# Ten pairs of gate blocks with seven block products for eight on half the contraction

## The diff under test

In each layer five pairs of neighbouring gate blocks (attention 2 and 3; conv 0 and 1, 2 and 3; retention 0 and 1, 2 and 3) take half of their contraction, chunks 0 and 1, as a product of 2x2 by 2x2 blocks: two token tiles, two chunks, two column blocks. It is done with seven block products and sums of weights and activations (Winograd's form of Strassen's method). The other half, chunks 2 and 3, is multiplied as before, in units placed between the products. Each block product has two units of six matmuls. VectorE adds raw chunks in place (`chunk_sum`), the sums of activations (`form_work`) are made once a layer, ScalarE and VectorE move and subtract partial results (`pair_copy`, `pair_rest_of`), and the eviction of a paired gate is an addition on VectorE and then a sigmoid on ScalarE. There are five raw slots for four, each chunk with a slot picked by last use; `post_gain` shares memory with `v_sb` and `q_sb`, and `prodT` with `probsT`. The order of blocks stays. Work between splits is placed by the count of matmuls ahead of it (`unit_after`), plus four units.

```diff
-RAW_SLOTS = 4
+RAW_SLOTS = 5
...
+PAIRED_GATES = {"attention": (2,), "conv": (0, 2), "retention": (0, 2)}
...
+PRODUCTS = {"p1": ((0, 0), None), "q5": ((0, 0), (1, 0)), "p6": ((0, 0), (1, 1)), "p7": ((1, 0), (1, 1)),
+            "q3": ((1, 1), None), "p2": ((0, 1), None), "q4": ((0, 0), (0, 1))}
+PAIR_ORDER = ("p1", 0, "q5", 0, "p6", 0, "p7", 0, "q3", 1, "p2", 1, "q4", 1, 1)
+PAIR_CHUNK_ORDER = ((0, 0), (1, 0), (0, 2), (1, 1), (0, 3), (1, 2), (0, 1), (1, 3))
+SUM_AFTER = {"q5": "p1", "p6": "q5", "p7": "p6", "q4": "p2"}
+def layer_units():
+    units, n = [], 0
+    while n < NBLOCKS:
+        if n in PAIRS:
+            at = [2 * CHUNK, 2 * CHUNK]
+            for step in PAIR_ORDER:
+                if step in PRODUCTS:
+                    units += [(step, n, part) for part in range(CHUNK // HALF)]
+                else:
+                    units.append(("half", n + step, at[step]))
+                    at[step] += HALF
+            n += 2
+        else:
+            units += [("half", n, k) for k in range(0, BLOCKS[n][2], HALF)]
+            n += 1
+    return units
...
+def raw_slots():
+    free_at, held, out = [None] * RAW_SLOTS, [0] * RAW_SLOTS, {}
+    for l in range(DEPTH):
+        for i in range(CHUNKS):
+            s = min(range(RAW_SLOTS), key=lambda s: (free_at[s] is not None, free_at[s] or (0, 0), s))
+            out[l, i] = s, held[s], free_at[s]
+            free_at[s] = l, LAST_USE[l, i]
+            held[s] += 1
+    return out
...
+def unit_after(n, at):
+    return next(h for h in range(HALVES) if STARTS[h] >= STARTS[FIRST_HALF[n]] + TILES * at)
...
+FORMS = {"p6": 0, "q3": 1, "p7": 2, "q5": 3}
+FORM_STEPS = ("whole", "sums", "lead", "trail")
+FORMS_FROM = 2 * B
+PAIR_COPY_DUE = {UNIT_AT[kind, n, 1] + AHEAD: (kind, n) for n in PAIRS for kind in ("p1", "p6", "p7")}
+PAIR_REST_DUE = {UNIT_AT[kind, n, 1] + AHEAD + 1: (kind, n) for n in PAIRS for kind in ("p6", "p7")}
+SUM_DUE = {UNIT_AT[before, n, 1]: (kind, n) for n in PAIRS for kind, before in SUM_AFTER.items()}
...
+        vq_sb = sb("vq_sb", [P, 2, TILES, COLS])
+        v_sb, q_sb = vq_sb[:, 0], vq_sb[:, 1]
+        post_gain = vq_sb[:, :, :, :].rearrange("p a t c -> p (a t c)")
...
-        prodT = sb("prodT", [P, HPB, 2 + SEQ])
         probs = sb("probs", [P, HPB, 3 * P])
         probsT = sb("probsT", [P, HPB, 3 * P])
+        prodT = probsT[:, :, 0:2 + SEQ]
+        sh_lead = sb("sh_lead", [P, len(FORMS), CHUNK, P], F32R)
+        sh_trail = sb("sh_trail", [P, len(FORMS), CHUNK, P], F32R)
...
+            def product(l, h, what, n, part):
+                slot = (l * HALVES + h) % SPLIT_SLOTS
+                p_step, q_step, again = STEP["pair", "p1", n], STEP["pair", "q5", n], False
+                if part == 0:
+                    if what == "p1":
+                        pe.wait_ge(*side_bank_free(l, p_step))
+                    elif what == "q5":
+                        pe.wait_ge(*side_bank_free(l, q_step))
+                        pe.wait_ge(form_trail, TILES * (l + 1))
+                    elif what in ("p6", "p7"):
+                        pe.wait_ge(pair_copied, 2 * pair_no(l, n) + 1 + (what == "p7"))
+                    elif what == "q3":
+                        pe.wait_ge(*bank_free(l, n + 1))
+                pe.wait_ge(*split_done(l, h))
+                if what in ("p1", "p6", "p7"):
+                    acc, again = side(l, p_step), what != "p1"
+                elif what == "q5":
+                    acc = side(l, q_step)
+                else:
+                    acc = {"q3": bank(n + 1, 0), "p2": bank(n, 0), "q4": bank(n, 1)}[what]
+                for i in range(HALF):
+                    k = HALF * part + i
+                    if what in FORMS:
+                        lead, trail = sh_lead[:, FORMS[what], k, :], sh_trail[:, FORMS[what], k, :]
+                    else:
+                        k_of, t = {"p1": (k, 0), "p2": (CHUNK + k, 0), "q4": (CHUNK + k, 1)}[what]
+                        lead, trail = hT_lead[:, k_of, tok(t)], hT_trail[:, k_of, tok(t)]
+                    wl = w_lead[:, slot, i * COLS:(i + 1) * COLS]
+                    wt = w_trail[:, slot, i * COLS:(i + 1) * COLS]
+                    opens = k == 0 and what in ("p1", "q5", "q3")
+                    closes = k == CHUNK - 1 and what != "q3"
+                    pe.matmul(acc[:, :], lead, wl, start=opens, stop=False, skip_group_check=again)
+                    pe.matmul(acc[:, :], lead, wt, start=False, stop=False, skip_group_check=again)
+                    last = pe.matmul(acc[:, :], trail, wl, start=False, stop=closes, skip_group_check=again)
+                last.then_inc(half_done, 1)
...
+                elif kind == "gate" and n in PAIR_OF:
+                    act.wait_ge(*moved_out(l, n))
+                    for t in range(TILES):
+                        cols = slice(COLS * j, COLS * (j + 1))
+                        act.activation(gates[:, t, cols], gates[:, t, cols], ACT.Sigmoid,
+                                       scale=x_rstd[:, t:t + 1]).then_inc(gate_ready, 1)
...
+            def pair_copy(l, what, n):
+                mixer, j = BLOCKS[n][3][1], BLOCKS[n][3][3]
+                t, col = {"p1": (0, j), "p6": (0, j + 1), "p7": (1, j)}[what]
+                act.wait_ge(*done_product(l, what, n))
+                if what == "p1" and MIXERS.index(mixer) == 1:
+                    for i in range(2):
+                        act.wait_ge(*moved_out(l, branch_block(MIXERS[0], j + i)))
+                elif what == "p1" and mixer == MIXERS[0] and j == 0 and l > 0:
+                    act.wait_ge(residual_out, l * (16 * OUT_BLOCKS))
+                elif what == "p1" and MIXERS.index(mixer) == 2:
+                    act.wait_ge(*merged_tiles(l, TILES * (j + 2)))
+                dst = gates[:, t, COLS * col:COLS * (col + 1)]
+                step = STEP["pair", "p1", n]
+                copied = act.activation(dst, side(l, step)[:, :], ACT.Copy)
+                if what == "p7":
+                    copied.then_inc(drained[bank_no(l, step)], 1)
+                else:
+                    copied.then_inc(pair_copied, 1)
+            def form_lead_of(l):
+                act.wait_ge(form_summed, 5 * (l + 1))
+                for t in range(TILES):
+                    act.activation(sh_lead[:, 2 * t:2 * t + 2], forms[:, 2 * t:2 * t + 2], ACT.Copy).then_inc(form_lead, 1)
...
+            def chunk_sum(l, what, n):
+                into, added = [CHUNK_LIST.index((n + i, c)) for i, c in PRODUCTS[what]]
+                dst = raw[:, SLOT_OF[l, into][0], :]
+                dve.wait_ge(*split_done(l, UNIT_AT[SUM_AFTER[what], n, CHUNK // HALF - 1]))
+                dve.wait_ge(*chunk_landed(l, into))
+                dve.wait_ge(*chunk_landed(l, added))
+                dve.tensor_tensor(dst, dst, raw[:, SLOT_OF[l, added][0], :], ALU.add).then_inc(summed, 1)
+            def pair_rest_of(l, what, n):
+                j, p_step, q_step = BLOCKS[n][3][3], STEP["pair", "p1", n], STEP["pair", "q5", n]
+                t, col = {"p6": (0, j + 1), "p7": (1, j)}[what]
+                if what == "p6":
+                    dve.wait_ge(*done_product(l, "q5", n))
+                    dve.wait_ge(pair_copied, 2 * pair_no(l, n) + 2)
+                else:
+                    dve.wait_ge(*step_drained(l, p_step))
+                rest = dve.tensor_tensor(gates[:, t, COLS * (j + 1):COLS * (j + 2)], side(l, q_step)[:, :],
+                                         gates[:, t, COLS * col:COLS * (col + 1)], ALU.subtract)
+                if what == "p6":
+                    rest.then_inc(pair_rest, 1)
+                else:
+                    rest.then_inc(drained[bank_no(l, q_step)], 1)
+            def form_work(l, what):
+                f11, f12, f21, f22 = [forms[:, f] for f in range(len(FORMS))]
+                if what == "whole":
+                    for t in range(TILES):
+                        k = slice(0, 2 * CHUNK)
+                        dve.tensor_tensor(forms[:, 2 * t:2 * t + 2].rearrange("p f k s -> p (f k) s"),
+                                          hT_lead[:, k, tok(t)].bitcast(F32), hT_trail[:, k, tok(t)].bitcast(F32),
+                                          ALU.add).then_inc(form_summed, 1)
+                elif what == "sums":
+                    dve.wait_ge(form_summed, 5 * l + 2)
+                    dve.tensor_tensor(f22, f21, f22, ALU.subtract).then_inc(form_summed, 1)
+                    dve.tensor_tensor(f21, f11, f21, ALU.subtract)
+                    dve.wait_ge(form_summed, 5 * l + 3)
+                    dve.tensor_tensor(f11, f22, f11, ALU.subtract).then_inc(form_summed, 1)
+                    dve.wait_ge(form_summed, 5 * l + 4)
+                    dve.tensor_tensor(f12, f12, f11, ALU.add).then_inc(form_summed, 1)
+                elif what == "trail":
+                    for t in range(TILES):
+                        dve.wait_ge(form_lead, TILES * l + t + 1)
```

(120 more changed lines are left out.)

159 lines of the change are left out of this document (92 added, 67 removed).

## What the kernel has to compute

```python
def hybrid_layer(x, pre_g, post_g, w_in, conv_w, conv_b, w_branch_a, w_branch_c, w_branch_r, w_out):
    h = rms_norm(x, pre_g)
    proj = h @ w_in
...
    o_a = dilated_mixture_attn(ah(q_a), ah(k_a), ah(v_a)).reshape(B, S, ATTN_WIDTH).astype(x.dtype)
    o_a = o_a * jax.nn.silu(z_a)
    o_c = b_c * causal_short_conv(c_c * u_c, conv_w, conv_b) * jax.nn.silu(z_c)
...
    o_r = retention(rh(q_r), rh(k_r), rh(v_r)).reshape(B, S, RET_WIDTH).astype(x.dtype)
    o_r = o_r * jax.nn.silu(z_r)
    merged = (jax.nn.sigmoid(g_a) * (o_a @ w_branch_a)
              + jax.nn.sigmoid(g_c) * (o_c @ w_branch_c)
              + jax.nn.sigmoid(g_r) * (o_r @ w_branch_r))
    y = merged @ w_out
    return x + rms_norm(y, post_g)
```

## Where the time went without the edit

| what | value |
|---|---|
| median of 3 executions | 2745.49 us (2745.38 to 2746.4) |
| span of the profiled execution | 2743.0 us |
| TensorE matmul busy | 2732.6 us (100%) |
| VectorE busy | 1924.2 us (70%) |
| ScalarE busy | 1222.0 us (45%) |
| matmuls | 12264 |
| granted TensorE clock, mean | 0.999 |
| DMA moved | 529.10 MB, mean 193 GB/s |

### Profiler output for the unedited kernel

One profiled execution on the slowest core, in us unless ns is written; L12 is line 12 of the kernel. 1 busy time (PEld: TensorE's weight loads), 2 busy tenths in 40 slices (PEclk: granted clock), 3 DMA queues, 4 the chain that ended last, 5 costly groups with the idle time before them and its releaser, 6 DMA issues.

```text
span 2743.0 us, 30433 instructions
## 1 busy us (share of the span) xinstructions
PE 2732.6 (100%) x12264; PEld 2268.3 (83%) x12264; DVE 1924.2 (70%) x2558; ACT 1222.0 (45%) x1404; POOL 27.5 (1%) x35
## 2 busy tenths in 40 slices
PE   9999999999999999999999999999999999999998
PEld 7888888888888888888878888888888888888887
DVE  6788744777655898858567887457676558977584
ACT  6454544444443334444454545444444433434443
POOL 0000000000000000000000000000000000000000
PEclk9999999999999999999999999999999999999999
DMA  9555566565555555556575555555656565555563
GB/s 333 184 172 196 170 200 194 190 199 188 196 195 190 184 184 176 182 195 221 180 238 175 184 190 179 197 188 187 202 193 198 188 197 177 191 171 182 199 215 138
DMA packets 264732, 529.10 MB, mean 193 GB/s; under 512 B 8464, under 2 KB 8848, under 8 KB 264336
## 3 DMA queue, kind: packets, MB, share of 16 engines
q1 hardware_dynamic: 260976, 517.50, 57.4%
q10 hardware_dynamic: 2608, 4.78, 0.5%
q0 software_dynamic: 1008, 4.87, 0.5%
HBM read 522.94 MB, written 4.19 MB: 192 GB/s over the span
## 4 chain that ended last, share of the span: by engine, by line
PE 99%; DVE 0%; issue 0%; ACT 0%; DVEq 0%; POOL 0%; POOLq 0%
PE ps L651 32%; PE ps L652 32%; PE ps L653 32%; PE ps L586 0%; PE ps L606 0%; PE ps L604 0%; PE ps L603 0%; PE ps L582 0%; PE ps L567 0%; PE ps L587 0%; PE ps L581 0%; PE ps L669 0%; DVE gates L1183 0%; DVE w_trail L913 0%; DVEq L231 0%
## 5 line engine op out<-in xcount | busy, mean ns | idle before, releaser
L913 DVE TENSOR_TENSOR w_trail<-raw,w_lead 128x1024 fp32r<-128x1024 f32 x973 | 1188.7, 1225 | 763.8 <-ACT w_lead L723 754.4
L723 ACT ACTIVATE w_lead<-raw 128x1024 fp32r<-128x1024 f32 x973 | 1028.3, 1060 | 1394.1 <-PE ps L653 1387.3
L651 PE MATMUL ps<-w_lead,hT_lead 128*128 128x512 f32 x3328 | 1299.1, 390 | 0.8 <-issue 0.4
L653 PE MATMUL ps<-w_lead,hT_trail 128*128 128x512 f32 x3328 | 1295.2, 389 | 0.0
L652 PE MATMUL ps<-w_trail,hT_lead 128*128 128x512 f32 x3328 | 1295.1, 389 | 0.0
L651 PEld LDWEIGHTS ps<-w_lead,hT_lead 128*128 128x128 f32 x3328 | 625.0, 188 | 131.1 <-issue 2.2
L653 PEld LDWEIGHTS ps<-w_lead,hT_trail 128*128 128x128 f32 x3328 | 624.9, 188 | 130.0
L652 PEld LDWEIGHTS ps<-w_trail,hT_lead 128*128 128x128 f32 x3328 | 625.1, 188 | 128.4
L651 PE MATMUL ps<-w_lead,oT_lead 128*128 128x512 f32 x576 | 224.3, 389 | 0.0
L653 PE MATMUL ps<-w_lead,oT_trail 128*128 128x512 f32 x576 | 224.1, 389 | 0.0
L652 PE MATMUL ps<-w_trail,oT_lead 128*128 128x512 f32 x576 | 224.1, 389 | 0.0
(11 more groups left out here) (102 smaller groups left out, 781.7 us busy)
## 6 DMA issues: line engine op xcount, KB each, us to landing
raw<-w_in SPq DMA_DIRECT2D x381, 1024.0 KB, 5.1
raw<-w_out SPq DMA_DIRECT2D x32, 1024.0 KB, 5.0
raw<-w_branch_a SPq DMA_DIRECT2D x24, 1024.0 KB, 5.0
raw<-w_branch_c SPq DMA_DIRECT2D x24, 1024.0 KB, 5.0
raw<-w_branch_r SPq DMA_DIRECT2D x24, 1024.0 KB, 5.0
raw<-w_in SPq DMA_DIRECT2D x5, 512.0 KB, 5.0
gates<-x SPq DMA_DIRECT2D x4, 512.0 KB, 13.5
post_gain<-post_norm_g POOLq DMA_DIRECT2D x2, 1024.0 KB, 8.2
```

The costliest lines, as they stand in the source:

```text
L651: pe.matmul(acc, lead[:, k, tok(t)], wl, start=(k == 0), stop=False)
L653: last = pe.matmul(acc, trail[:, k, tok(t)], wl, start=False, stop=(k == BLOCKS[n][2] - 1))
L723: act.activation(w_lead[:, h % SPLIT_SLOTS, :], raw[:, i % RAW_SLOTS, part:part + HALF * COLS], ACT.Copy).then_inc(lead_ready, 1)
L913: dve.tensor_tensor(w_trail[:, s, :], raw[:, i % RAW_SLOTS, part:part + HALF * COLS], w_lead[:, s, :].bitcast(F32), ALU.subtract).then_inc ...
```

## On the chip

New time over old: 1.0272, so slower.

| | before | after |
|---|---|---|
| median | 2745.51 us | 2820.8 us (2817.5 to 2822.78) |
| ratio | | 1.0272, 95% interval 1.0258 to 1.0285 |
| span of the profiled execution | 2743.0 us | 2818.5 us (its own time 2820.58 us) |
| VectorE busy | 1924.2 us | 2129.1 us |
| matmuls | 12264 | 12144 |

The change makes the kernel 75.3 us slower. The 120 matmuls are gone, so with their 27.2 us (120 x 0.2267, the spacing of starts in an undisturbed stage) the change costs 102.5 us elsewhere. The rows that answer to the earlier trace rows are these: waits by releaser (total, times, longest), two groups of ScalarE's and then TensorE's longest; conv's gate stage in two halves; and the costliest groups.

The account below looks back on a forecast made before the run. The prediction took TensorE to bound the kernel: 2745.5 us less 27.0 us of matmuls saved plus 56 us of waits gave 2774.5 us. It was shaded to 2771 us for overlapping VectorE starts, range 2744 to 2792.

Parts of the forecast that it names:

- the right sign: Whole kernel: slower at chance 0.80, within 0.2% at 0.07, faster by over 0.2% at 0.13.
- What is saved: TensorE's path, ten pairs: 12 matmuls fewer each, 120 x 0.2247 = 27.0 us.
- What is lost: Added TensorE waits around the paired gates and sums of activations: 28 us a layer, 56 us in all.
- VectorE's backlog: First pair of conv and retention: VectorE still has the last group's work, 12.4 us, for retention about 13 us.
- the work added to it: VectorE, each pair: splits from 16 to 22, four chunk sums of 2.4 us, six operations near 0.68 us.
- The clock: TensorE: clock at full level, matmuls 0.2247 us each.
- ScalarE should keep up: ScalarE, busy 20 of 44 us in a plain stretch of gate blocks, should keep up.
- Attention's pair: Attention's gate blocks: TensorE waits 1.5 us for the pair in each layer.
- Conv and retention: Their gate pairs, each layer: TensorE waits 10 and 1.5 us in conv, 11 and 3 us in retention.
- One us for the sums of activations: Preparing the sums of activations in each layer: TensorE waits 1 us.
- The way to a faster kernel: Split weights far enough ahead: first pairs' waits shrink to about 3 us each, vanish elsewhere, giving 2731 us.

## Review

### Why the forecast had the right sign and too small a size

The main cause is the work on VectorE. It splits the weights for TensorE through four slots, and a pair needs 22 splits for 16, four chunk sums of 2.29 us and six small operations more; the busy time of VectorE rose by 205 us over ten pairs. Nine tenths of the loss arise in six gate stages, where this falls together with what VectorE still has to do for the mixer's last group. Four measurements show it. With the chunk sums cut to 128 columns the kernel took 2768.2 us for 2820.8. With 26 us of the last groups' transposes left out it took 2795.3 us, 25.5 us less. With the first pair of conv and of retention taken back, so that the second stood clear of that work, it took 2754.9 us, and conv's remaining pair ran without a wait, with VectorE busy 35.2 of 42 us; in the first half of conv's gate stage with both pairs it was busy 45.3 us, where a pair's matmuls take 40.8. With the sums kept but spread over two units it took 2810.9 us, so bursts are a minor part.

Point by point:

- **What is saved.** Foretold: 120 matmuls, 27.0 us. They are gone, and at the measured spacing of 0.2267 us they are worth 27.2 us. Right. The forecast's 0.2247 us, from a count in a stretch of 44 us, is 1% low; a pair's 180 matmuls take 40.8 us and not 40.4.
- **What is lost.** Foretold: 56 us of TensorE's waits, from stepping the units with VectorE's durations. Measured: 75.3 + 27.2 = 102.5 us. The main mechanism, VectorE's backlog, was right, and so was the work added to it: about 21 us a pair foretold, 20.5 measured. What failed is this term of the sum, 46 us too small: per layer 9.0 us too small in attention, 6.4 in conv, 7.9 in retention. The next four points say what it left out; their sizes overlap and do not add up.
- **The clock.** The forecast took full clock throughout. Behind waits of TensorE of about 3 us it fell: between 338 and 351 us of the span it waited 2.83, 1.07 and 3.01 us, the granted clock was 0.50 of full in the 5.5 us behind that, which is the lower of the two levels (1.2 GHz), and starts lay 0.42 us apart for 0.227 us. Over the kernel 88 matmuls were so spaced for 9 before, 16 us. The mean granted clock was 0.991 for 0.999 before, so about 0.008 x 2818 / 0.5 = 45 us more passed at half speed. The Trainium skill ("TensorE: Matmul & The Clock Gate", Terms) puts the price of throttled time at about that time x (1 - K/N), one half here, which gives an estimated 22 us. The trace agrees in kind and has 16 us, as TensorE was waiting in part of that time.
- **ScalarE should keep up.** This step failed. By busy time it had room (46%), but in its program the sigmoid of a paired gate waited for VectorE's addition and stood ahead of the next split, so VectorE then sat idle 2.35 us. With that sigmoid two units later, and no work changed, the kernel took 2799.2 us: 21.6 us less. With the chunk sums of 128 columns as well it took 2756.7 us, 11.5 us less than with these sums alone, so half of this gain is the same time as the sums'. A second step waits in the same way: ScalarE's leading part of the last group's gated output stands ahead of a split and waits for VectorE, and VectorE then sits idle 2.1 to 2.2 us in each of the six gate stages. In conv TensorE waits for the split behind it, 3.29 and 3.77 us. The idle time was there before the change too, when TensorE did not wait, and no run moved it.
- **Attention's pair, 1.5 us foretold.** It cost 11.1 and 10.0 us. The forecast put this pair near nothing and counted the last group's work for conv and retention alone. The last group's transposes fall in the first half of this pair too (they are placed four units later than their index reads), and VectorE shows them between sums and splits without a gap. With 4.4 us of them left out this stage took 4.6 and 3.4 us less.
- **Conv and retention.** A loss of 11.5 and 14 us a layer was foretold; measured 17.9 and 21.9. Of retention's, 3.8 us lie before its gates: the first chunk sum stands ahead of the last transpose of k, and the score matmuls wait for it. With the sums cut to 128 columns this part lost 1.8 instead of 3.8 us.
- **One us for the sums of activations.** In layer 1 the stage that holds them did not grow. The first stage of layer 0 grew by 1.3 us; in the six experiments, none of which has an edit there, it took 273.0 to 274.5 us, so most of this can be scatter.
- **The way to a faster kernel** named in the forecast, split weights staying far enough ahead, was met only in conv's second pair with the first one taken back, which gave 2.1 of its 2.7 us; retention's gave 0.7.

Two things add up to less than the whole: with the chunk sums cut to 128 columns and the sigmoid two units later, 38 us remain above 2745.5 - 27.2 = 2718.3 us. The added splits, what is left of the sums, the transposes of the last groups, ScalarE's second wait ahead of a split and the clock can share them; how much each has was not separated, and a deeper ring of split slots was not tried.

### What to carry to other kernels

Fewer multiplications on the bounding engine pay only if the engine that feeds it has the room for the added operands at that very place: sum the feeder's work over the stretch (here splits, sums and the leftover work of the last group) against the bounding engine's new, shorter time, and put the new scheme where that stretch is emptiest. In a chain of engines that each run in program order, look at what stands ahead of the feeding operation on every engine, even one that is half idle: one step that waited for the others was moved behind two splits here, with no work changed, and gave 21.6 us. If waits appear on TensorE, add the matmuls that then run at the lower clock.

### What the runs showed of the hardware

Before its last instructions the granted clock fell ten times, each time in or just behind a TensorE wait of 2.3 to 5.5 us, which the forecast had not counted. It did not fall at every such wait: those of 2.83 us at 340.7 and 3.29 us at 2593.8 passed at full clock. A fall adds to the wait: VectorE's lateness of 3 us cost a further 2.6 us in attention's gate stage of layer 0 (13 matmuls at 0.43 us). TensorE's busy time shows none of the saving: it is 2736.0 us for 12144 matmuls against 2732.6 us for 12264. Of the 30.6 us by which it exceeds 2732.6 - 27.2, 16 are matmuls at half clock; part of the rest can be the modelled ends, as a matmul counts 0.39 us or more ahead of a wait and 0.227 in a stream. The Trainium skill ("Perfetto Trace Analysis", Identifying the Most-Contended Engine) warns that the busy share of matmuls is no measure of how near the engine is to its peak, and this trace agrees: 97% busy in a kernel that lost 102 us to waits and clock.
